# Prompt attention placed inside the sample attention of a decoder trunk, with the sample's turn of probabilities first

## The chip, the cores and the metric

The kernel runs on one core of one Trainium2 chip. The metric is device time in microseconds; the time before is the median of three runs. A profile is one further execution, taken by the hardware profiler. Five engines work side by side: TensorE (PE, with its weight loads as PEld), VectorE (DVE), ScalarE (ACT), GpSimd (POOL) and SyncE (SP). The last two here issue transfers above all; POOL issues the gathers from the paged cache.

## The reference

Two equal layers run over 576 tokens of width 1024: 512 tokens of one prompt and 64 of eight sample sequences, 8 tokens each, whose past of 4096 tokens lies in a paged cache. One layer is:

```
z        = x @ w_in        # pool 256 | q-latent 384 | kv-latent 256 | rope-key 32 | u 256 | v 256 | 3 gates x 1024
branch A = multi-scale causal pooling of z              -> w_pool_out
branch B = latent attention, 8 heads, latent 256 + rotary key 32 -> w_mla_out
branch C = spatial gating MLP in chunks of 128           -> w_gmlp_out
x <- LN1(ALPHA*x + W_out(sum_i sigmoid(g_i) * branch_i))
x <- LN2(ALPHA*x + ConvGatedFFN(x))
```

Branch B has two parts. `prompt_attend` is causal attention of the 512 prompt tokens over themselves. `sample_attend` lets each sample's 8 tokens attend to its 4096 cached positions and to its own new ones:

```
s = (q_lat . ckv + q_pe . kpe) * MLA_SCALE     # latent 256 and rotary 32, from the cache pages
p = softmax(where(k_pos <= q_pos, s, -inf))
o = p . ckv                                    # then the head's value map w_uv
```

Everything is float32. Large products are made from high and low parts (`three`: high x high, low x high, high x low).

## The kernel before

A layer runs through the input projection, the preparation of the branches, a meeting of all engines (`meet`), the sample attention, the prompt attention, a second meeting, a loop over eight tiles of gates and mix, the output projection with its norm, and the FFN with its norm. Each engine has its own program, and the order within it is written out by hand; semaphores with counted waits tie the programs together. Only buffers shared between stages (one piece of memory under several names) set more order.

The sample attention has 32 units (`NU2`) for one layer; unit u is a quarter of the pages of sample u // 4. A unit's keys arrive by four indirect gathers of 128 rows each, issued by POOL. Three units of four are gathered in a wide form (`RAWF`, 1088 numbers a row, where the keys also lie turned by feature), and every fourth in a narrow form (`RAWT`, 576 numbers a row). TensorE turns the narrow ones' keys itself (`turn_keys`, line 1181), and ScalarE and VectorE copy the turned keys from PSUM (`KT2`). A unit's latent scores are line 1223 (wide) or 1205 (narrow), the rotary ones line 1194, in two halves with a wait between. VectorE finds the maximum (`maximum`), ScalarE the exponentials, TensorE turns the probabilities (`turn_probs`, line 1211) and multiplies them with the values (`values`, line 1238). TensorE always works on the values of unit u - 1 behind the scores of unit u. A gather of unit u waits until the values of unit u - 4 are done (`pv_mm`), since that frees its buffer.

Then prompt keys and values are made from the latents (lines 957 to 959, called by `prompt_keys` and `prompt_values`; the splits of their weights lie in the last two units). The prompt attention follows: 16 prompt units v (4 pairs of heads x 4 tiles of 128 queries, the last query tile first, so 4, 3, 2 and 1 key tiles). `scores` is lines 1343 to 1351, the maxima line 1831, the exponentials line 834, the scaling by the sum line 1851, the turn line 1360, the values line 1371. Scores run two units ahead of turns and three ahead of values. The samples' outputs (line 1320) and values (line 1333) lie in it. ScalarE and VectorE split the first two weights of the mix loop there (`weight_hi`, `weight_lo`), and behind the second meeting they split X into high and low parts (`XH`, `XL`, lines 526 and 1429). TensorE's gate 0 (line 969) starts on these.

Of the kernel before, what the change touches and what calls it, by code (L numbers as in the profile page):

```python
# [46 lines left out]
NF = 3  # L47
# [47 lines left out]
N_MEET = 2  # L95
# [7 lines left out]
def build(nc, x_t, cache_rows, cache_wide, page_table, branch_in, w_uk, w_ukt, w_uv, state_ffn_t, params,  # L103
          w_units, consts, o_y, o_ckv, o_kpe, o_pool_p, o_pool_s, o_tail, o_gv):
    n_pool = cache_rows.shape[1] // HP
    ctx = ExitStack()
    with ctx:
# [26 lines left out]
        XH = at("XH", [P, DT, T], F32R, r_xs)  # L134
        XL = at("XL", [P, DT, T], F32R, r_xs + DT * TB)
        LSQ = at("LSQ", [P, DT, T], F32, r_xs + DT * TB)
# [16 lines left out]
        CKL = at("CKL", [P, KT, T], F32R, o); o += KT * TB  # L153
        assert o <= r_m + 17 * TB
# [20 lines left out]
        OLS = at("OLS", [P, KT, 512], F32, r_q)  # L175
        WUKT = at("WUKT", [P, 4, KL], F32, r_q + 4096)
        WUV = at("WUV", [P, KT, 512], F32, r_q + 8192)
        QSF = at("QSF", [P, KT, 512], F32, r_q + 12288)
        QSP = at("QSP", [P, 512], F32, r_q + 16384)

        RAWT = at("RAWT", [P, NQ, ROW], F32, r_z + 6 * TB)
        RAWF = [at(f"RAWF{n}", [P, NQ, FROW], F32, o) for n, o in enumerate((r_xs, r_xs + NQ * FROW * 4, r_w))]
        assert 2 * NQ * FROW * 4 <= 2 * DT * TB
        QSR = at("QSR", [P, KT, 512], F32, r_w + NQ * FROW * 4)
        assert NQ * FROW * 4 + 4096 <= 6 * UW * 4
        KT2 = at("KT2", [P, 2, KT, 512], F32, r_z)
        PT = at("PT", [P, 4, P], F32, r_z + 8192)
# [14 lines left out]
        o = r_xs  # L202
        VT8 = at("VT8", [P, 4, 512], F32, o); o += 8192
        PP = at("PP", [P, 6, SEQ], F32, o); o += 12288
        KNH = at("KNH", [P, 4, SEQ], F32R, o); o += 8192
        KNL = at("KNL", [P, 4, SEQ], F32R, o); o += 8192
        WUKH = at("WUKH", [P, KT, 512], F32R, r_xs)
        WUKL = at("WUKL", [P, KT, 512], F32R, r_xs + 4096)
        WUVH = at("WUVH", [P, KT, 512], F32R, r_xs + 8192)
        WUVL = at("WUVL", [P, KT, 512], F32R, r_xs + 12288)  # L210
        assert o <= r_xs + 2 * DT * TB
        WUK2 = at("WUK2", [P, KT, 512], F32, r_q + 4096)
        PTB8 = at("PTB8", [P, 2, 2, SEQ], F32, r_q)
        MAX = at("MAX", [P, 2, 16, 2], F32, r_t + 4096)
        SUM = at("SUM", [P, 2, 16, 2], F32, r_t + 4096 + 256)
# [1936 lines left out]
```

## Time and profile before

| | us |
|---|---|
| median of three runs | 2258.89 |
| lowest, highest | 2256.39, 2262.33 |
| profiled execution, its own time | 2261.12 |
| its span | 2259.3 |

In the profile TensorE is busy for 2162.2 us (96% of the span), VectorE for 1201.4 (53%), ScalarE for 832.9 (37%), POOL for 402.8 (18%). The mean granted clock of TensorE is 0.982 of full speed. Busy shares mix stages with different limits, and TensorE's busy time contains short waits inside a group. So the chain of waits is the view to begin with: it is followed back from the last instruction, each step to what released it. Its share is 77% for TensorE, 9% VectorE and 4% DMA. A window on it shows one stage.

The page's transfers: 125.85 MB came through the queue of the gathers, 164.80 MB through that of the weights. Columns of the rows below are start and length in us unless said otherwise; "x16" is the number of instructions in a group, and the brackets hold the idle time of the engine before it and what ended it.

### The profile page before, as it was taken

The page shows a single profiled execution, that of the slowest core. Times are in us where ns is not written, and L with a number is a line of the kernel's source. Part 1 is how long each engine was busy: PE and PEld are TensorE (multiplying, and loading weights), DVE is VectorE, ACT ScalarE, POOL GpSimd, SP SyncE. Part 2 cuts the span into 40 slices and gives each one's busy share as a digit, 9 for nine tenths or more (in the row PEclk, how much of TensorE's full clock was granted, in tenths as well). Part 3 has the DMA queues.
Part 4 walks back from the last instruction along what each step waited for, and adds up shares of the span by engine and source line. Part 5 has one row for each costly group of instructions (what it writes and reads, how often), then busy time and mean ns, then how long its engine had stood idle before and what let it go on. Part 6 is the DMA issues. An engine that isn't in the chain of part 4 may idle for free.

```text
span 2259.3 us, 43333 instructions
## 1 busy us (share of the span) xinstructions
PE 2162.2 (96%) x17502; PEld 1936.7 (86%) x17502; DVE 1201.4 (53%) x2030; ACT 832.9 (37%) x1548; POOL 402.8 (18%) x403
## 2 busy tenths in 40 slices
PE   8989999999998999999999899999999999999998
PEld 8865556899998999999999655568999989999997
DVE  4743336533378762566667322375333777626665
ACT  4323334433345431333443232344223454313334
POOL 0036640000034000000340466300000340000002
PEclk9989999999999999999999899999999999999999
DMA  7159971022242232224432699611222422222252
GB/s 245 65 179 336 349 276 38 30 92 80 98 155 88 90 101 79 74 74 161 134 124 73 231 344 325 222 39 47 84 78 99 156 95 92 96 75 75 83 185 76
DMA packets 83023, 301.79 MB, mean 134 GB/s; under 512 B 10384, under 2 KB 15376, under 8 KB 82768
## 3 DMA queue, kind: packets, MB, share of 16 engines
q1 hardware_dynamic: 45360, 164.80, 22.0%
q0 software_dynamic: 32768, 125.85, 15.7%
q10 hardware_dynamic: 4768, 9.37, 1.2%
q8 instruction: 90, 1.47, 0.3%
q14 instruction: 37, 0.30, 0.0%
HBM read 294.02 MB, written 4.90 MB: 132 GB/s over the span
## 4 chain that ended last, share of the span: by engine, by line
PE 77%; DVE 9%; DMA 4%; issue 3%; ACT 3%; POOL 2%; DVEq 1%; POOLq 1%; SPq 0%; ACTq 0%
PE PS L969 60%; DMA m_RAWF<-in_cache_wide,m_IDXS 3%; PE PS L1238 3%; PE PS L1223 3%; DVE m_WL L1429 2%; POOL m_RAWF L512 2%; PE PS L1194 1%; PE PS L1181 1%; PE PS L1205 1%; ACT m_WH L526 1%; PE PS L1211 1%; DVE m_X L1463 1%; DVE m_XL L1474 1%; PE PS L1000 1%; DVE m_MAX L1831 1%
## 5 line engine op out<-in xcount | busy, mean ns | idle before, releaser
L969 PE MATMUL PS<-m_XH,m_WH 128*128 128x288 f32 x2560 | 735.5, 299 | 32.6 <-DVE m_WL L1429 18.2
L969 PE MATMUL PS<-m_XL,m_WH 128*128 128x288 f32 x2560 | 726.4, 296 | 0.0
L969 PE MATMUL PS<-m_XH,m_WL 128*128 128x288 f32 x2560 | 584.8, 298 | 0.0
L969 PEld LDWEIGHTS PS<-m_XH,m_WH 128*128 128x128 f32 x2560 | 485.9, 190 | 39.3 <-DVE m_WL L1429 21.0
L1429 DVE TENSOR_TENSOR m_WL<-m_WS,m_WH 128x1024 fp32r<-128x1024 f32 (+2 forms) x284 | 369.1, 1302 | 236.4 <-ACT m_WH L526 226.5
L969 PEld LDWEIGHTS PS<-m_XL,m_WH 128*128 128x128 f32 x2560 | 486.5, 190 | 0.8
L526 ACT ACTIVATE m_WH<-m_WS 128x1024 fp32r<-128x1024 f32 (+2 forms) x284 | 315.2, 1113 | 299.9 <-PE PS L969 284.5
L969 PEld LDWEIGHTS PS<-m_XH,m_WL 128*128 128x128 f32 x2560 | 424.9, 190 | 0.0
L463 POOL TENSOR_TENSOR m_XS<-m_X 128x288 f32<-128x288 f32 x8 | 10.6, 1325 | 1321.5 <-DVE m_X L1483 1320.5
L969 PE MATMUL PS<-m_HH,m_WH 128*128 128x288 f32 x704 | 205.6, 299 | 8.1 <-DVE m_WL L1429 7.6
L512 POOL DMA_INDIRECT m_RAWF<-in_cache_wide,m_IDXS x192 | 182.1, 948 | 140.9 <-issue 86.4
L969 PE MATMUL PS<-m_HL,m_WH 128*128 128x288 f32 x704 | 203.9, 297 | 0.0
L969 PE MATMUL PS<-m_HH,m_WL 128*128 128x288 f32 x704 | 180.9, 298 | 0.0
L1753 DVE TENSOR_SCALAR_CACHE_REDUCE PS<-PS,m_NMX 128x512 f32<-128x512 f32 x64 | 48.5, 758 | 176.5 <-PE PS L1194 147.7
L969 PEld LDWEIGHTS PS<-m_HH,m_WH 128*128 128x128 f32 x704 | 133.9, 190 | 9.2 <-DVE m_WL L1429 8.1
L969 PEld LDWEIGHTS PS<-m_HL,m_WH 128*128 128x128 f32 x704 | 134.1, 191 | 0.2
L1223 PE MATMUL PS<-m_RAWF,m_QSF 64*64 64x256 f32 x768 | 117.3, 401 | 10.2 <-DMA m_RAWF<-in_cache_wide,m_IDXS 10.1
L969 PEld LDWEIGHTS PS<-m_HH,m_WL 128*128 128x128 f32 x704 | 124.1, 190 | 0.0
L1930 DVE TENSOR_SCALAR m_CC<-m_EB,m_PARS 128x592 f32<-128x592 f32 x88 | 51.9, 590 | 123.7 <-ACT m_EB L526 123.6
L1223 PE MATMUL PS<-m_RAWF,m_QSR 64*64 64x256 f32 x768 | 116.7, 401 | 0.0
L512 POOL DMA_INDIRECT m_RAWT<-in_cache_rows,m_IDXS x64 | 61.7, 964 | 231.9 <-issue 142.3
L875 ACT ACTIVATE m_SIG<-PS 128x576 f32<-128x576 f32 x48 | 31.4, 654 | 180.5 <-PE PS L969 180.5
(284 smaller groups left out, 3313.8 us busy)
## 6 DMA issues: line engine op xcount, KB each, us to landing
m_WS<-in_w_units SPq DMA_DIRECT2D x232, 512.0 KB
m_WS<-in_w_units SPq DMA_DIRECT2D x48, 704.0 KB
m_RAWF<-in_cache_wide,m_IDXS POOLq DMA_INDIRECT x192, 6.5
m_WS<-in_w_units SPq DMA_DIRECT2D x4, 576.0 KB
out_y<-m_X SPq DMA_DIRECT2D x8, 288.0 KB, 2.2
m_BRI<-in_branch_in ACTq DMA_DIRECT2D x2, 760.0 KB, 5.5
m_CST<-in_consts SPq DMA_DIRECT2D x1, 1426.5 KB, 9.9
m_X<-in_x_t SPq DMA_DIRECT2D x4, 288.0 KB, 5.5
```

What stands on the lines that cost most here:

```text
L512: pool.indirect_dma_start(raw_of(u)[:, q, :], None, source.rearrange("l n c -> (l n) c"), bass.IndirectOffsetOnAxis(ap=IDXS[:, l, g:g + 1] ...
L526: return nc.scalar.activation(out, in_, ACT.Copy)
L875: nc.scalar.activation(h2(SIG[:, g, :]), pair(g % 2), ACT.Sigmoid)\
L969: mm = pe.matmul(out(half), w(part, k), x(k)[:, half_of(half)], start=(k == 0 and part == 0 and x is xh), stop=(k == last and part == 1))
L1000: mm = pe.matmul(PS[:, bank + h, 0:HT], C["ones"], x[:, h * HT:(h + 1) * HT], start=(k == 0), stop=(k == len(tiles) - 1))
L1181: mm = pe.transpose(PS[:, 2 + 2 * half + ct, (2 * c + j) * P:(2 * c + j + 1) * P], raw_of(u)[:, 2 * half + c, at0:at0 + P], ident)
L1194: mm = pe.matmul(out[:, :, j, :], QSP[rows, rows_of], raw_of(u)[rows, c::2, 2 * KL:ROW], start=start, stop=stop)
L1223: pe.matmul(PS[64 * c:64 * c + 64, score_bank(u) + h, 0:256], weights, raw_of(u)[rows, c::2, at0:at0 + P], start=(g == 0), stop=False)
L1238: mm = pe.matmul(PS[64 * c:64 * c + 64, 7, 0:KL], PT[:, a, 64 * c:64 * c + 64], raw_of(u)[:, 2 * (a // 2) + c, j * KL:(j + 1) * KL], start ...
L1429: return dve.tensor_tensor(out, x, hi.bitcast(F32), ALU.subtract)
L1753: dve.tensor_scalar(s0, s0, -SCALE, NMX[:, b, j:j + 1], ALU.mult, ALU.min, accum_out=NMX[:, b, j + 1:j + 2]).then_inc(S["s_max"], 1)
L1930: dve.tensor_scalar(cc, e[:, 2:CV], tap(2), PARS[:, bass.ds(l * NPAR + C_CB + c, 1)], ALU.mult, ALU.add)
```

## The change

Every unit is gathered in the wide form into four equal buffers (`RAW`), and the narrow copy of the cache is no longer an input. One of the buffers lies where X was. X therefore is read back before the mix loop: from the input in layer 0, from a copy in DRAM (`x_save`, written by a POOL transfer at the end of layer 0) in layer 1. The first gather of a layer is issued before its input projection, the second when the query weights are through, the third and fourth at the meeting.

The prompt's keys and values are made right after the meeting. The prompt attention is no stage of its own: an even unit u carries the scores of prompt unit v = u // 2, an odd one its turn and its values. In both, the turn of the sample probabilities of unit u - 1 stands ahead of the prompt's piece. The rotary scores have one form with 64 rows and two masked queries (`QSPZ0`, `QSPZ1`) in place of two halves with a wait between. The second meeting is gone, the first tile of the mix loop is written out on its own, and the samples' merge, outputs and values are placed in it.

```
-                for u in range(1, NU2):
-                    landed(u)
-                    if u % 4 == 0:
-                        rope_scores(u, 0, start=True)
-                        turn_keys(u, 0)
...
-                        scores_by_feature(u, (2, 3))
-                        rope_scores(u, 1, stop=True).then_inc(S["s_mm"], 1)
-                    values(u - 1)
...
+                for u in range(NU2):
+                    v = u // 2
                     pe.wait_ge(S[f"g_landed{u % 4}"], 16 * NQ * landings(l, u))
...
+                    latent_scores(u, (0, 1))
+                    if u >= 1:
+                        turn_probs(u - 1)
+                    if u % 2 == 0:
+                        prompt_scores(v)
                     else:
...
+                        turn_prompt_probs(v)
+                    latent_scores(u, (2, 3))
+                    rotary_scores(u)
+                    if u >= 1:
+                        values(u - 1)
+                    if u % 2 == 1:
+                        prompt_weighted(v)
                 turn_probs(NU2 - 1)
...
                 values(NU2 - 1)
```

The new pieces on TensorE that the loop calls:

```
+                def rotary_scores(u):
+                    rows_of = slice(u // 4 * 64, (u // 4 + 1) * 64)
+                    for j in range(2):
+                        for c in range(2):
+                            for h in range(2):
+                                rows = slice(64 * h, 64 * h + 64)
...
+                                mm = pe.matmul(out[:, :, j, :], QSP[j][rows, rows_of], raw_of(u)[rows, c::2, 2 * KL:ROW],
+                                               start=False, stop=(j == 1))
+                    mm.then_inc(S["s_mm"], 1)
...
+                def prompt_scores(v):
...
+                        pe.wait_ge(S["yb_lo"], l * 17 + v)
+                        pe.wait_ge(S["a_pt1"], l * 16 + v)
+                    out = [PS[:, 4 + e, :] for e in range(2)]
...
+                def turn_prompt_probs(v):
+                    for e in range(2):
+                        pe.wait_ge(S["a_scaled"], l * 32 + 2 * v + e + 1)
+                        for k in range(prompt_unit(v)[1] + 1):
+                            mm = pe.transpose(PS[:, 4 + e, k * P:(k + 1) * P], PP[:, e, k * P:(k + 1) * P], ident)
+                        mm.then_inc(S["a_turned"], 1)
...
+                def prompt_weighted(v):
+                    i, qt, q = prompt_unit(v)
+                    for e in range(2):
+                        pe.wait_ge(S[f"a_pt{e}"], l * 16 + v + 1)
```

VectorE's loop, the query's two masked copies, ScalarE's end of the loop, and the waits of SP and POOL:

```
-                dve.tensor_copy(QSP[:, :].rearrange("p (b h t) -> p h b t", b=DB, h=HEADS),
...
+                for j in range(2):
+                    dve.tensor_scalar(QSP[j][:, :].rearrange("p (b h t) -> p h b t", b=DB, h=HEADS),
...
+                for u in range(NU2):
+                    v = u // 2
+                    if u % 2 == 0:
+                        maxima(v)
+                        maximum(u)
+                        scale(v)
+                        if u >= 1:
+                            accumulate(u - 1)
+                    else:
+                        first_head(v)
+                        maximum(u)
+                        accumulate(u - 1)
+                        weighted_lo(v)
...
+                weight_hi(l * NU + U_MIX)
+                act.wait_ge(S["pv_mm"], CREDIT["pv_mm"] + l * NU2 + NU2 - 1)
+                for k in range(3):
+                    rows_hi(k)
                 probs(NU2 - 1)
...
+                weight_hi(l * NU + U_MIX + 1)
+                act.wait_ge(S["pv_mm"], CREDIT["pv_mm"] + l * NU2 + NU2)
+                for k in range(3, DT):
+                    rows_hi(k)
...
+                sp.wait_ge(S["pv_mm"], CREDIT["pv_mm"] + l * NU2 + 29)
                 past(sp)
...
+                for c in range(4):
+                    k = slice(2 * c, 2 * c + 2)
+                    sp.dma_start(X[:, k, :], (x_save if l else x_t)[:, k, :]).then_inc(S[f"x_in{c}"], 16)
...
+                    if u >= 4:
+                        pool.wait_ge(S["pv_mm"], CREDIT["pv_mm"] + l * NU2 + u - 3)
...
-                    source = cache_wide if u % 4 else cache_rows
```

TensorE in one unit of the sample attention, in the order of its program. `m_RAWF` (before) and `m_RAW` (after) are gathered keys, `m_QSF` and `m_QSR` the latent queries, `m_QSP` and `m_QSPZ` the rotary ones, `m_PRB` the sample's probabilities; before:

```order
L1211 MATMUL PS<-m_CST,m_PRB 128x128 [waits s_s_exp]
L1211 MATMUL PS<-m_CST,m_PRB 128x128 x3
L1223 MATMUL PS<-m_RAWF_89,m_QSF 64x256
...
L1194 MATMUL PS<-m_RAWF_89,m_QSP 64x2x64 [waits s_even_mm]
L1194 MATMUL PS<-m_RAWF_89,m_QSP 64x2x64 x3
L1238 MATMUL PS<-m_RAWF_88,m_PT 64x256 [waits s_o_acc,s_pt_ev]
L1238 MATMUL PS<-m_RAWF_88,m_PT 64x256 x7
```

The same place of an even unit after, with the prompt's scores (`m_KNH`, `m_KNL`, `m_KPF` are prompt keys):

```order
L1247 MATMUL PS<-m_CST,m_PRB 128x128 [waits s_s_exp]
L1247 MATMUL PS<-m_CST,m_PRB 128x128 x3
L1272 MATMUL PS<-m_KNH,m_QNH 128x384 [waits s_a_pt1,s_yb_lo]
L1272 MATMUL PS<-m_KNH,m_QNH 128x384
L1274 MATMUL PS<-m_KNH,m_QNL 128x384 x2
L1276 MATMUL PS<-m_KNL,m_QNH 128x384 x2
L1278 MATMUL PS<-m_KPF,m_QPE 128x384 x2
L1280 MATMUL PS<-m_CST 128x128 x2
L1227 MATMUL PS<-m_RAW_91,m_QSF 64x256
...
L1238 MATMUL PS<-m_RAW_91,m_QSPZ_87 64x2x64 x4
L1238 MATMUL PS<-m_RAW_91,m_QSPZ_66 64x2x64 x4
L1256 MATMUL PS<-m_RAW_90,m_PT 64x256 [waits s_o_acc,s_pt_ev]
```

Ten matmuls of the prompt stand between the turn and the second half of the unit's latent scores, and the rotary scores run without the wait on `s_even_mm`.

VectorE in the prompt attention before; `m_MAX` and `m_SUM` are a prompt unit's maxima and sums, `m_PP` its probabilities, `m_PTB` the turned ones:

```order
L1831 TENSOR_REDUCE m_MAX<-PS 128x2 [waits s_a_s_mm]
L1833 TENSOR_SCALAR m_MAX<-m_MAX 128x2
L1842 COPY m_PTB_115<-PS 128x384 [waits s_a_pv,s_a_turned]
L1849 RECIPROCAL m_SUM<-m_SUM 128x1 [waits s_a_exp]
L1851 TENSOR_SCALAR m_PP<-m_PP,m_SUM 128x128
```

VectorE after, over an even and an odd unit; `m_NMX`, `m_LR` and `m_OAC` are the sample's running maxima, sums and outputs:

```order
L1759 TENSOR_REDUCE m_MAX<-PS 128x2 [waits s_a_s_mm]
L1761 TENSOR_SCALAR m_MAX<-m_MAX 128x2
L1742 TENSOR_SCALAR PS,m_NMX<-PS,m_NMX 128x2x256 [waits s_s_mm]
L1769 RECIPROCAL m_SUM<-m_SUM 128x1 [waits s_a_exp]
L1771 TENSOR_SCALAR m_PP<-m_PP,m_SUM 128x384
L1769 RECIPROCAL m_SUM<-m_SUM 128x1 [waits s_a_exp]
L1771 TENSOR_SCALAR m_PP<-m_PP,m_SUM 128x384
L1751 SCALAR_TENSOR_TENSOR m_LR<-m_LR,m_AL,m_SU 128x1 [waits s_o_acc,s_pv_mm,s_s_exp]
L1753 SCALAR_TENSOR_TENSOR m_OAC<-m_OAC,m_AL,PS 128x256
L1778 COPY m_PTB_96<-PS 128x384 [waits s_a_pv,s_a_turned]
L1742 TENSOR_SCALAR PS,m_NMX<-PS,m_NMX 128x2x256 [waits s_s_mm]
```

The sample's maximum (line 1742) now stands between a prompt unit's maxima and its scalings, and the copy of turned probabilities ahead of the next maximum.

POOL at the start of a layer before, the gathers of units 0 to 3 and 4:

```order
L512 DMA m_RAWT<-in_cache_rows,m_IDXS 128x576 [waits s_yc,s_pv_mm]
L512 DMA m_RAWT<-in_cache_rows,m_IDXS 128x576 x3
L512 DMA m_RAWF_88<-in_cache_wide,m_IDXS 128x1088 [waits s_pv_mm,s_met_dve,s_met_pe,s_met_act]
...
L512 DMA m_RAWF_90<-in_cache_wide,m_IDXS 128x1088 [waits s_s_mm,s_pv_mm]
L512 DMA m_RAWF_90<-in_cache_wide,m_IDXS 128x1088 x3
L512 DMA m_RAWT<-in_cache_rows,m_IDXS 128x576 [waits s_pv_mm]
```

POOL after, the same units:

```order
L523 DMA m_RAW_89<-in_cache_wide,m_IDXS 128x1088 [waits s_mask,s_n_lo]
L523 DMA m_RAW_89<-in_cache_wide,m_IDXS 128x1088 x3
L523 DMA m_RAW_90<-in_cache_wide,m_IDXS 128x1088 [waits s_mm_done0,s_w_lo]
L523 DMA m_RAW_90<-in_cache_wide,m_IDXS 128x1088 x3
L523 DMA m_RAW_91<-in_cache_wide,m_IDXS 128x1088 [waits s_met_dve,s_met_pe,s_met_act]
L523 DMA m_RAW_91<-in_cache_wide,m_IDXS 128x1088 x3
L523 DMA m_RAW_92<-in_cache_wide,m_IDXS 128x1088 x4
L523 DMA m_RAW_89<-in_cache_wide,m_IDXS 128x1088 [waits s_pv_mm]
```

Two units are gathered ahead of the meeting in place of one, and all have 1088 numbers a row.

## Rows read from the trace of the kernel before

**Rows 1.** Chain of waits, layer 0: start, length, what ended last.

```profile
136.82 1.07 PE PS L1171 x4
...
143.48 1.90 PE PS L1181 x8
...
151.60 1.94 PE PS L1257 x8
...
169.00 0.59 PE PS L1211 x4
169.59 1.02 PE PS L1223 x16
170.99 1.88 PE PS L1238 x16
...
344.52 1.88 PE PS L1238 x16
...
417.56 42.47 PE PS L969 x300
```

**Rows 2.** Busy time by stretches: PE, PEld, DVE, ACT, POOL, clock, DMA share, GB/s.

```profile
137.00:157.00 20.00, 17.29 (x112) 12.86 (x112) 8.58 (x24) 5.09 (x15) 11.20 (x12) 0.75 0.88 314
...
217.00:237.00 20.00, 19.58 (x230) 11.63 (x228) 6.48 (x16) 6.42 (x16) 13.28 (x14) 1.00 0.98 358
...
297.00:317.00 20.00, 18.86 (x236) 10.65 (x228) 5.51 (x15) 5.63 (x14) 12.95 (x14) 1.00 0.90 306
```

**Rows 3.** Chain of waits, layer 1, one gather after a unit's values.

```profile
1367.26 0.76 issue
...
1371.78 7.99 DMA m_RAWF<-in_cache_wide,m_IDXS
```

**Rows 4.** Timeline of all engines before the meeting: the query's rotary copy.

```profile
135.85 0.68 DVE L1720 COPY m_QSP<-PS 128x512 f32<-128x512 f32 x1
```

**Rows 5.** Timeline at the end of the sample attention.

```profile
345.05 0.71 ACT L815 ACTIVATE m_KPZ<-m_Z,m_CST 128x512 f32<-128x512 f32 x1
...
351.69 0.39 PE L958 MATMUL PS<-m_WUVL,m_CKH 128*128 128x512 f32 x1
...
351.92 0.39 PE L959 MATMUL PS<-m_WUVH,m_CKL 128*128 128x512 f32 x1
```

**Rows 6.** Timeline of TensorE, first units of the prompt attention.

```profile
353.04 0.50 PE L1343 MATMUL PS<-m_KNH,m_QNH 64*128 64x512 f32 x2 [0.73 <-issue]
...
355.43 0.44 PE L1343 MATMUL PS<-m_KNH,m_QNH 64*128 64x384 f32 x2
...
357.35 3.68 PE L1320 MATMUL PS<-m_DG,m_OAC 128*128 128x64 f32 x32
360.96 0.39 PE L1343 MATMUL PS<-m_KNH,m_QNH 64*128 64x256 f32 x2
...
362.58 1.20 PE L1333 MATMUL PS<-m_OLS,m_WUV 128*64 128x64 f32 x32
363.71 1.10 PE L1360 MATMUL PS<-m_CST,m_PP 128*128 128x128 f32 x8
...
367.04 1.09 PE L1371 MATMUL PS<-m_PTB,m_VT 128*64 128x128 f32 x16
```

**Rows 7.** Timeline of all engines, one prompt unit with four key tiles.

```profile
385.50 1.23 DVE L1831 TENSOR_REDUCE m_MAX<-PS 128x2 f32<-128x1024 f32 x1 [1.16 <-PE PS L1351]
...
388.35 1.05 ACT L526 ACTIVATE m_WH<-m_WS 128x1024 fp32r<-128x1024 f32 x1
...
388.73 0.49 DVE L1851 TENSOR_SCALAR m_PP<-m_PP,m_SUM 128x512 f32<-128x512 f32 x1
...
391.19 1.22 DVE L1429 TENSOR_TENSOR m_WL<-m_WS,m_WH 128x1024 fp32r<-128x1024 f32 x1
```

**Rows 8.** Timeline of all engines, X split into parts behind the second meeting.

```profile
415.94 4.70 ACT L526 ACTIVATE m_XH<-m_X 128x576 fp32r<-128x576 f32 x8 [0.57 <-DVEq L344]
416.65 4.77 DVE L1429 TENSOR_TENSOR m_XL<-m_X,m_XH 128x576 fp32r<-128x576 f32 x7 [0.96 <-ACT m_XH L526]
```

More of the change, by code:

```diff
@@ L46 @@
 NU2 = DB * NG // NQ
-NF = 3
 HP = P // 2
@@ L873, in _, with mix_tile @@
+                def mix_tile(i, first=False):
                     for g in range(3):
@@ new lines, in _ @@
+                prompt_values(0, 4)
+                prompt_values(1, 5)
+                pe.wait_ge(S["in_pt"], l + 1)
+                for t in range(4):
+                    mm = pe.matmul(PS[:, 7 - t // 2, t % 2 * KL:(t % 2 + 1) * KL], PT[0:NS, t, :], VN[:, :], start=True, stop=True)
+                mm.then_inc(S["in_pv"], 1)
+                pe.wait_ge(S["kn_lo"], l * 4 + 3)
+                prompt_values(2, 2)
+                pe.wait_ge(S["kn_lo"], l * 4 + 4)
+                prompt_values(3, 3)
@@ new lines, in latent_scores @@
+                def latent_scores(u, groups):
+                    rows_of = slice(u // 4 * 64, (u // 4 + 1) * 64)
+                    for g in groups:
+                        for c in range(2):
+                            for h in range(2):
+                                rows = slice(64 * h, 64 * h + 64)
+                                weights = (QSF if g % 2 == h else QSR)[rows, g // 2, rows_of]
+                                at0 = KEYS_AT + g * P
+                                pe.matmul(PS[64 * c:64 * c + 64, score_bank(u) + h, 0:256], weights,
+                                          raw_of(u)[rows, c::2, at0:at0 + P], start=(g == 0), stop=False)
@@ L1376, in _, with mix_tile @@
-                for u in range(19):
-                    if u < 16:
-                        scores(u)
-                    if u == 1:
-                        sample_outputs()
-                    if u == 2:
-                        sample_values()
-                    if 2 <= u < 18:
-                        turn_probs(u - 2)
-                    if u >= 3:
-                        values(u - 3)
-                meet(pe, "met_pe", l, 1)
-                with pe.Fori(0, DT) as i:
+                def mix_tile(i, first=False):
@@ L1393, in _ @@
                         tile_of(l, u + g, g % 2, m + g // 2, g % 2, DT, of(XH), of(XL),
-                                parts="xr_lo", before=l * DT)
+                                parts="xr_lo", before=l * DT, among=(0, swap_sums) if first and g == 1 else None)
+                        if first and g == 1:
+                            sample_outputs()
+                        if first and g == 2:
+                            sample_values()
                     pe.wait_ge(S["y_lo"], l + 1)
@@ L1907, in _ @@
                     weight_lo_in_loop(u + 5, 1)
+                mix_tile(0, first=True)
+                with dve.Fori(1, DT) as i:
+                    mix_tile(i)
                 for u in (2, 3):
```

665 lines of the change are left out of this document (292 added, 373 removed).

## The prediction

> **What bounds the kernel now.** I read four views in this order: the chain of waits over one layer's attention, the table of busy time by stretches, the chain again in the second layer for the gathers, and last the timeline of single engines for durations.
>
> The chain of the first layer [rows 1] shows TensorE's own matmuls as what ends last nearly everywhere. Three stretches matter. From 136.82 to 346.40 (344.52 + 1.88) stands the sample attention: 32 units of 512 cached keys, each with scores, a turn of its probabilities and values. From there to 417.56 stands the prompt attention with its keys and values, 71.2 us. At 417.56 the first gate tile begins. Together that is 280.7 us a layer, and only this stretch is touched.
>
> The prompt part is not full of work: its matmuls are some 52 us (below) beside 11 us of keys and values and 5 of the samples' outputs, and the chain there shows maxima on VectorE between them. The sample part waits for something else. In the stretches [rows 2] the queue moved 358 GB/s at a share of 0.98 in one window and 306 at 0.90 in another, so transfers are close behind TensorE. The gather's own chain [rows 3] is: values of a unit end at 1367.26, the gather of the unit four later is issued and lands at 1371.78 + 7.99 = 1379.77, 12.5 us later.
>
> **The change, term by term (per layer, against these 280.7 us).**
>
> *Before the meeting.* The query's rotary part is now written twice, masked, instead of once. That is one more copy like the one of 0.68 us [rows 4], directly in VectorE's way to the meeting. ScalarE makes the second masked rotary key earlier, 0.71 us [rows 5], also ahead of work that the meeting waits for. Both are taken in full: +1.4. Their lower bound is 0, if the other engine is later.
>
> *Preparation after the meeting.* The samples' own scores stay (136.82 to 143.48, 6.7 us) [rows 1]. The prompt's keys and values come here: 4 blocks each, 6 matmuls a block, 48 in all, 0.23 us from start to start (351.69 to 351.92) [rows 5], 11.0 us. Turn and values of the samples' own part cost 0.6 and 1.9 us (151.60). For the wait on the split weights I put 0.5, from one VectorE operation of that size, and 1.5 because the granted clock of this stretch was 0.75 [rows 2]: a part of the matmuls will run at 1.2 GHz. Sum 22.2. The splitting of these weights no longer stands at the loop's end, where it was hidden.
>
> *The loop.* All units now have the wide form, so the turning of keys on TensorE and its two copies of PSUM go. A unit costs 16 latent matmuls twice at 1.02 (169.59), the turn 0.59 (169.00 to 169.59), rotary scores, and values 1.88 [rows 1]. The new rotary form (8 matmuls of 64 rows with no wait between its halves) isn't in the trace. Its bounds are 0.51, half of the 16 latent ones, and 0.76, two halves of 0.38 (170.61 to 170.99); I take 0.60. So 5.11 a unit, 163.5 for 32; the bounds move that by -3 and +5.
>
> Into every second unit go the scores of one prompt unit, into the other its turn and values. Scores, start to start [rows 6]: 2.39 for four key tiles (353.04 to 355.43), 1.92 for three, 1.62 for two (360.96 to 362.58), and 1.62 for one, as two are computed there. That is 7.55 for a pair of heads. Turns: 20 at 1.10/8 = 0.137, 2.75. Values: 40 at 1.09/16 = 0.068, 2.73. So 13.0 a pair and 52.1 for four. The loop has 215.6 us of TensorE's work. The last turn and values (2.5) fall behind it, so 213.1 up to the end of its last prompt values.
>
> *What covers the waits there.* The prompt's probabilities are ready 389.22 - 385.50 = 3.7 us after VectorE began the maxima [rows 7] (maxima, exponentials on ScalarE, two scalings). They now also pass the sample's maximum on VectorE, but between the scores and the turn TensorE has two latent halves, rotary and values, over 5 us. So that wait closes. The sample's probabilities are turned one latent half and one values block after their scores, 2.9 us as before; the turn stands ahead of the prompt pieces, so TensorE stops there if the chain over VectorE and ScalarE is longer than that, and prompt work does not cover it. On POOL, a unit issues four gathers, some 5.5 us (the 4.52 before the landing in [rows 3] holds the issue of three) against 6.7 of a mean unit.
>
> *The transfers.* Each unit moves 4 x 128 x 1088 x 4 B = 2.23 MB. In 6.74 us (215.6/32) that asks for 331 GB/s, under the 358 of the busiest window [rows 2]. A gather may be issued two units ahead: 12.4 us for two units with one key tile, 14.7 with four, against the 12.5 above. It is just enough, and no more.
>
> *The tail.* TensorE's gate 0 has 48 matmuls at 0.12, 5.8 us. It now finds only three rows of X ready, since the other rows lie where unit 31's data is. ScalarE must split a weight (1.05) [rows 7] and three rows (0.59 each, 4.70/8) [rows 8] before it copies the last turned probabilities (0.6); values take 1.88 and end at +5.6. VectorE then has the last accumulation (1.2), five low parts at 0.68 [rows 8] and a weight's at 1.22 [rows 7], to about +11.4; with the last matmuls gate 0 ends near +12.7. So +6.9 against its 5.8. It could be 3 (the last turned probabilities copied before the weight) or 10 (X lands late). The samples' outputs and values, 3.6 (357.35 to 360.96) and 1.1 [rows 6], move into the first mix tile, +4.8. For their waits 0.5.
>
> Sum: 1.4 + 22.2 + 213.1 + 6.9 + 4.8 + 0.5 = 248.9, 31.8 less than 280.7. For waits that I can't see in the loop (turns of samples, two-unit gathers at 12.4) I take 2.9, between 0 and 8: 28.9 a layer, 57.8 for two. The profiled execution took 2261.1 us, its span 2259.3; 2261.1 - 57.8 = 2203.3. The median is 2.2 below the profiled run: **2201**.
>
> **Rivals.**
>
> *Transfers pace the loop.* Before, the queue made 358 in one window but 306 GB/s in another of the same loop [rows 2]. At 306 a unit takes 7.28 us, 233.0 for 32: +17.4, less the 2.9 already allowed: +14.5 a layer, about **2230**. For it speaks that four units now ask for 8.91 MB where three wide ones and a narrow one (128 x 576 x 4 B a gather, 1.18 MB) asked for 7.86; against, that the low window held waits on free buffers, so it is no limit of the queue.
>
> *VectorE holds up the issue of gathers.* The scalings of prompt probabilities (0.49 each [rows 7], SBUF to SBUF) used to run after the last gather; now two stand in every second unit. If POOL can't issue a gather beside them, the four of two such units, 2 us, are added to a chain of 12.5 that has nothing to spare, of which half shows in every fourth unit: +8 a layer, about **2217**. The trace before has no such pair side by side, so it says nothing for or against.
> The Trainium skill (SBUF — State Buffer, section "Who interferes with whom") states this as a rule: VectorE in a two-port mode, which a tensor_scalar can enter, holds a pair of ports that GpSimd needs, and the later one waits in full. No run so far shows it here.
>
> *The gain is lost at both ends.* X (2.36 MB) is read back, 6.6 us at 358 GB/s, behind the last gathers, and two early gathers (4.46 MB, 12.5 us) stand among the weights of the input projection. If both delay TensorE in full, with the two waits of the save and the reload (some 5 us), 24 a layer go: about **2250**. Against it: early gathers have the whole projection to land.
>
> *Slower: the gather chain sets the loop.* A buffer is refilled only after its values, so four units can't be faster than the chain (T) plus the two units around it, near 13.5 us; 32 units take 8 x (T + 13.5). It decides from T = 13.5 on (215.6/8 less 13.5), and the loop eats the whole gain at T = 17.1. At T = 19, since all buffers queue behind each other, it is +44 less 29: 15 a layer slower, about **2290**. For it: T is 12.5 in a loop that was already short of data, and every gather is the larger kind. Against it: the queue had 0.98 share with T no longer than that.
>
> **Chances.** Forecast 0.62, transfers 0.20, issue held up 0.06, ends 0.06, gather chain 0.06. The forecast's own range is 2187 to 2213 (allowance 0 to 8, tail 3 to 10, rotary). The range goes to 2184 and, over the transfers' case, to 2238. What a measurement can tell from no change is 0.3%, 6.8 us: faster is under 2252.1. The forecast, both middle rivals and a half of the ends give 0.89 for faster, 0.04 for same, and the gather chain with a part of the ends 0.07 for slower.
>
> **What would show it.** In the profile after: from the first of the samples' own scores to the loop's first latent matmul about 22 us; one unit without a gap near 5.1 plus its prompt piece (7.5 with four key tiles); the loop near 213 to 219; in the stretches 330 GB/s or a little over, and TensorE busy in full. If transfers pace, the chain of waits names the gathers at nearly every unit and the rate stays near 306. If VectorE holds up the issue, the gaps between POOL's gathers grow from 0.3 us at the scalings. Wrong in the tail: gate 0 ends much later than 12.7 us after the loop's last prompt values, with X's landing as the releaser. The whole forecast is wrong if the loop takes over 235 us, or if the projection before it becomes longer by more than 2 us.

## The result and the profile after

The changed kernel takes 2184.38 us (median of 8 runs, 2175.78 to 2186.0) against 2256.34 for the kernel before on the same chip. The ratio is 0.9672, with a 95% interval from 0.9655 to 0.9689: 72 us faster. The forecast was 58 us faster and 2201 us. Direction and mechanism hold, the size does not: the median lies at the very edge of the range (2184) and below the forecast's own (2187 to 2213), and the gain is a quarter larger than forecast.

The first line of the page after (its span is 2174.3 us). TensorE has 75 us less of busy time than the page of before states, and the same number of instructions:

```profile
PE 2087.3 (96%) x17502; PEld 1910.9 (88%) x17502; DVE 1185.5 (55%) x2004; ACT 802.5 (37%) x1502; POOL 401.5 (18%) x404
```

The chain of waits after, layer 0, from the samples' own scores (line 1181) into the loop (start, length, what ended last; it answers to [rows 1]):

```profile
136.86 1.09 PE PS L1181 x4
...
167.70 0.87 PE PS L1287 x8
...
169.60 0.44 PE PS L1238 x16
...
171.92 0.87 PE PS L1296 x16
```

Line 1238 is the new rotary form, 0.44 us for a unit. Lines 1287 and 1296 are a prompt unit's turn and values with four key tiles, 0.87 each, where the rows of before had 1.10 and 1.09 [rows 6]. The same chain further on, at each pair of heads' first turn, and then at the loop's end:

```profile
219.32 0.87 PE PS L1287 x8
...
270.93 0.87 PE PS L1287 x8
...
360.62 7.28 DMA m_WS<-in_w_units
368.36 1.81 ACT m_XS L540 x3
370.72 1.95 PE PS L1256 x16
372.66 6.74 PE PS L979 x48
```

A group of eight units takes 51.6 us (219.32 to 270.93), and 51.7 the next time. From 159 to 367 TensorE has three waits (what waited, for what; us in total, times, longest): for the gather of the last unit, for the exponentials in the second unit, and for the prompt's values in the first:

```profile
PE PS L1227 <- DMA m_RAW<-in_cache_wide,m_IDXS: 1.9, 1, 1.9
PE PS L1247 <- ACT m_AL L808: 1.6, 1, 1.6
PE PS L1272 <- DVE m_VT L1736: 0.4, 1, 0.4
```

TensorE's timeline has the first latent matmul of the loop, and at its end the last turn and the wait for its copy:

```profile
159.15 0.43 PE L1227 MATMUL PS<-m_RAW,m_QSF 64*64 64x256 f32 x1
...
367.13 0.66 PE L1247 MATMUL PS<-m_CST,m_PRB 128*128 128x128 f32 x4
370.72 1.95 PE L1256 MATMUL PS<-m_RAW,m_PT 128*64 128x256 f32 x16 [2.94 <-ACT m_PT L540]
```

So the preparation takes 22.3 us (136.86 to 159.15). The loop runs from there to the end of its last prompt values at 367.1, 208.0 us, and gate 0 ends at 379.40, 12.3 after it.

Stretches of the kernel after; the last three columns are granted clock, DMA share and GB/s:

```profile
237.00:257.00 20.00, 20.00 (x264) 13.11 (x264) 8.51 (x29) 7.33 (x23) 11.31 (x12) 1.00 0.98 359
...
377.00:397.00 20.00, 20.00 (x180) 19.59 (x178) 8.63 (x16) 9.31 (x11) 0.00 (x0) 1.00 0.26 80
```

TensorE is busy in full, and gate 0 runs at the full 2.4 GHz (granted clock 1.00). In the kernel before it did not. The same view of that kernel, around its gate 0 (from 417.56, [rows 1]):

```profile
400.00:417.00 17.00, 14.24 (x136) 9.90 (x134) 12.13 (x38) 9.05 (x31) 0.00 (x0) 0.99 0.00 1
417.00:424.00 7.00, 6.44 (x28) 6.47 (x29) 6.32 (x9) 6.98 (x10) 0.00 (x0) 0.53 0.00 0
```

TensorE had gaps in the prompt attention's last 17 us (busy for 14.24) and waited 2.5 for X; then it ran at 1.2 GHz for about 6 us. Its matmuls of that time start 0.24 apart, later ones 0.13:

```profile
417.94 0.45 PE L969 MATMUL PS<-m_XL,m_WH 128*128 128x288 f32 x1
418.18 0.45 PE L969 MATMUL PS<-m_XH,m_WH 128*128 128x288 f32 x1
...
423.65 0.30 PE L969 MATMUL PS<-m_XL,m_WH 128*128 128x288 f32 x1
423.78 0.30 PE L969 MATMUL PS<-m_XH,m_WH 128*128 128x288 f32 x1
```

With 24 of 48 at the lower clock, gate 0 took 5.9 + 24 x 0.132 = 9.1 us before, not the 5.8 of the forecast. In the three other layers traced of the kernel before it took 7.8 to 8.0.

The changed kernel has a gap of its own there, the 2.94 us ahead of the last sample values. In the layer shown the clock held, and these values took 1.95. In the five other layers traced of this kernel the gap was 2.9 to 4.1, the clock fell, and they took 3.1 to 3.6. The same place in the third trace (timeline, then the stretch with the clock in the third column from the end):

```profile
370.54 3.61 PE L1256 MATMUL PS<-m_RAW,m_PT 128*64 128x256 f32 x16 [2.94 <-ACT m_PT L540]
```

```profile
370.00:374.00 4.00, 3.46 (x16) 1.72 (x16) 1.55 (x3) 1.43 (x3) 0.00 (x0) 0.57 0.44 131
```

So part of the lower clock has moved from gate 0 to the last values, and the first trace's layer 0 does not show it.

### The profile page after: what moved, and what is told of

It is laid out like the page before. It is cut to its first block, busy times and chain, and to the rows that moved or that the text cites. A ratio compares the mean times of both kernels' runs of the same rounds, so it can differ in the third digit from the quotient of the medians.

```text
span 2174.3 us, 43156 instructions
## 1 busy us (share of the span) xinstructions
PE 2087.3 (96%) x17502; PEld 1910.9 (88%) x17502; DVE 1185.5 (55%) x2004; ACT 802.5 (37%) x1502; POOL 401.5 (18%) x404
## 4 chain that ended last, share of the span: by engine, by line
PE 86%; DVE 7%; ACT 3%; DMA 2%; issue 1%; DVEq 0%; SPq 0%; ACTq 0%
PE PS L979 63%; PE PS L1227 6%; PE PS L1256 5%; DMA m_WS<-in_w_units 2%; DVE m_WL L1399 2%; PE PS L1247 2%; PE PS L1238 1%; PE PS L1280 1%; ACT m_WH L540 1%; DVE m_X L1433 1%; DVE m_XS L1444 1%; PE PS L1278 1%; PE PS L1287 1%; PE PS L1296 1%; PE PS L1010 1%
## 5 line engine op out<-in xcount | busy, mean ns | idle before, releaser
L979 PE MATMUL PS<-m_XS,m_WH 128*128 128x288 f32 x5120 | 921.2, 297 | 28.7 <-DVE m_WL L1399 19.0
L979 PEld LDWEIGHTS PS<-m_XS,m_WH 128*128 128x128 f32 x5120 | 767.2, 190 | 37.1 <-DVE m_WL L1399 22.2
L979 PE MATMUL PS<-m_XS,m_WL 128*128 128x288 f32 x2560 | 583.5, 297 | 0.0
L979 PEld LDWEIGHTS PS<-m_XS,m_WL 128*128 128x128 f32 x2560 | 423.9, 189 | 0.0
L523 POOL DMA_INDIRECT m_RAW<-in_cache_wide,m_IDXS x256 | 243.2, 950 | 429.9 <-PE PS L1256 137.8
L1227 PE MATMUL PS<-m_RAW,m_QSF 64*64 64x256 f32 x1024 | 140.0, 389 | 1.9 <-DMA m_RAW<-in_cache_wide,m_IDXS 1.9
L1227 PE MATMUL PS<-m_RAW,m_QSR 64*64 64x256 f32 x1024 | 138.3, 389 | 0.0
L1256 PE MATMUL PS<-m_RAW,m_PT 128*64 128x256 f32 x1024 | 125.8, 388 | 6.8 <-ACT m_PT L540 6.8
L1256 PEld LDWEIGHTS PS<-m_RAW,m_PT 128*64 128x64 f32 x1024 | 68.2, 137 | 46.0 <-issue 11.2
L1227 PEld LDWEIGHTS PS<-m_RAW,m_QSF 64*64 64x64 f32 x1024 | 63.3, 132 | 28.6 <-issue 21.3
L979 PE MATMUL PS<-m_MH,m_WH 128*128 128x288 f32 x256 | 76.6, 299 | 4.7 <-DVE m_WL L1399 4.2
```

The source lines that it names most:

```text
L523: pool.indirect_dma_start(raw_of(u)[:, q, :], None, cache_wide.rearrange("l n c -> (l n) c"), bass.IndirectOffsetOnAxis(ap=IDXS[:, l, g:g ...
L979: mm = pe.matmul(out(half), w(part, k), x(k)[:, half_of(half)], start=(k == 0 and part == 0 and x is xh), stop=(k == last and part == 1))
L1227: pe.matmul(PS[64 * c:64 * c + 64, score_bank(u) + h, 0:256], weights, raw_of(u)[rows, c::2, at0:at0 + P], start=(g == 0), stop=False)
L1256: mm = pe.matmul(PS[64 * c:64 * c + 64, 7, 0:KL], PT[:, a, 64 * c:64 * c + 64], raw_of(u)[:, 2 * (a // 2) + c, j * KL:(j + 1) * KL], start ...
```

## The experiments

To compare them, one stage is read from each trace: from the first of the samples' own scores to the first branch product of the first mix tile (first starts of the matmuls on `m_CKS` and on `m_YBH`), once per layer. All that the change moves lies in it, but for the query's copies ahead of the meeting, X's copy and the early gathers.

| kernel | median us | stage, layer 0 / 1, us |
|---|---|---|
| before, first trace | 2256.34 | 304.1 / 305.2 |
| before, second trace | 2251.99 | 301.6 / 302.4 |
| changed, first trace | 2184.38 | 261.7 / 262.8 |
| changed, again | 2183.53 | 263.3 / 262.9 |
| changed, third (control of the last batch) | 2181.17 | 262.9 / 262.9 |
| turn of sample probabilities behind the prompt's piece | 2180.81 | 261.8 / 260.7 |
| old rotary form | 2208.88 | 275.8 / 274.9 |
| prompt's pieces cut | 2137.52 | 237.6 / 239.1 |
| half of the gathers | 2181.44 | 261.0 / 261.4 |
| both of these | 2113.87 | 227.9 / 228.0 |
| other order at the loop's end | 2178.02 | 260.6 / 260.7 |
| X saved and first gather later | 2178.6 | 263.2 / 263.1 |
| both of these | 2173.78 | 260.3 / 260.4 |

**The changed kernel again**, without an edit.

> The changed kernel as it is, once more, to have a second trace of it and a control on this chip. Theory 1 (the extra gain lies in TensorE's work of the loop, which is the same in every run): 2178 to 2187 us, each group of eight units 51.6 us as in the first trace, and what differs from run to run lies outside the loop, as lower clock in some stretch. Theory 2 (transfers pace the loop and chance decides how well they flow): the groups of eight units differ from run to run by over 0.5 us, and the difference of runs is in the loop.

Measured: 2183.53 us. The stage is 263.3 and 262.9, within 1.6 of the first trace, though this execution's span is 12 us longer (2186.4). Every group of eight units takes 51.6 or 51.7 us, as in the first trace. So most of what differs from run to run lies outside, and the loop is nearly the same each time: theory 1. The last control says the same:

> The changed kernel as it is, on the same chip as the two others: 2180 to 2186 us, with 105 us from the last product of layer 0 to the layer 1 latent split.

Measured: 2181.17 us, stage 262.9 twice, groups of eight units 51.6, and 107.1 us for that stretch.

**The kernel before again**, without an edit.

> The kernel before once more, for a second trace. In its first trace the stretch from the samples' own scores to the second mix tile took 304 us a layer, 42 more than in the changed kernel, 84 in all, but the medians differ by only 68 to 72. Theory 1: the old loop's length changes from run to run, since it waits for gathers, and its first trace caught a long one: now 296 to 301 us a layer. Theory 2: the stretch is 304 again, and what differs lies outside it (clock in the FFN, the first loads).

Measured: 2251.99 us, stage 301.6 and 302.4. Neither theory in full: the stage was 2.5 to 2.8 shorter a layer than in the first trace, and the rest of the kernel 5 us shorter too. The first trace of before was a long one, that of the changed kernel a short one (2176.2 against a median of 2184.4); this is why two profiles differ by 85 us and the medians by 72.

**The turn of sample probabilities behind the prompt's piece**, on TensorE:

```
-                    if u >= 1:
-                        turn_probs(u - 1)
                     if u % 2 == 0:
                         prompt_scores(v)
                     else:
                         turn_prompt_probs(v)
+                    if u >= 1:
+                        turn_probs(u - 1)
```

> The turn of sample probabilities moved behind the prompt's piece in every unit, on TensorE alone. Theory 1: behind the later turn there are still 1.46 us of latent and rotary scores ahead of the values, and the copy of the turned probabilities takes about 0.6, so nothing waits: within 3 us of the control. Rival: the copy on ScalarE meets the prompt's exponentials or the second copy, and the values wait 0.3 to 1 us in each unit: 10 to 30 us a layer slower, 2205 to 2245 us.

Measured: 2180.81 us against 2183.53 for the changed kernel in the same batch, ranges overlapping. Theory 1: nothing waits for it. The loop even gets a little shorter, 51.0 to 51.3 us a group of eight units in place of 51.6, and the stage 1.5 a layer. The chain of this kernel, an odd unit (line 1287 the prompt's turn, 1247 the sample's) and the end of the prompt's scores in an even one:

```profile
219.16 1.02 PE PS L1227 x16
220.18 1.02 PE PS L1287 x8
221.21 0.44 PE PS L1247 x4
221.65 1.02 PE PS L1227 x16
...
1306.48 0.64 PE PS L1280 x4
1307.12 0.44 PE PS L1247 x4
```

In the odd unit the prompt's turn now takes 1.02 and the sample's 0.44, where it was 0.87 and 0.59: 1.46 in sum both times. Whichever follows the matmuls of line 1227 pays 0.15 more; these have the form 64 x 64 (64*64 in the profile: rows and columns of TensorE's array that one of them takes). The other, which follows a turn of its own form, 128 x 128, does not pay. In the even unit the sample's turn follows line 1280, also 128 x 128, and pays nothing: this is the 0.6 a group. The kernel before has the same price in its chain, in a unit where the sample's turn stands between two turns of keys (line 1181), all 128 x 128, the first of them behind rotary scores of 32 x 64:

```profile
173.25 1.02 PE PS L1181 x8
174.27 0.44 PE PS L1211 x4
174.71 0.87 PE PS L1181 x8
```

This is also why my rows were too dear: the prompt turn and the values that I read [rows 6] each stood behind matmuls of another form and took 1.03 and 1.02 to the next start, and their busy lengths of 1.10 and 1.09 reach into what follows. In the loop they follow a turn and values of their own form. The 0.87 for eight turns behind another turn already stood in the trace of before.

**The old rotary form** in the changed kernel:

```
+                    if half == 1:
+                        pe.wait_ge(S["even_mm"], l * NU2 + u + 1)
...
-                                rows = slice(64 * h, 64 * h + 64)
+                                rows = slice(64 * h + 32 * j, 64 * h + 32 * j + 32)
...
-                    latent_scores(u, (0, 1))
+                    latent_scores(u, (0,))
+                    rotary_scores(u, 0)
+                    latent_scores(u, (1,))
```

> The rotary scores as before the change: two halves of four matmuls with 32 rows, the first between the latent halves and the second at the end, with a wait between. Theory 1 (TensorE's work sets the loop): two halves cost 0.38 each as in the trace before, against 0.44 for the eight new ones, so 0.32 a unit, 10 us a layer, about 2204 us. Rival (transfers set the loop): the extra work disappears in waits for gathers, within 4 us of the control.

Measured: 2208.88 us, 25 slower than the control, stage 12.6 longer a layer than the mean of the changed kernel. Theory 1, and more than it said. One unit of its chain (line 1240 is the rotary part):

```profile
236.00 0.59 PE PS L1227 x8
236.59 0.38 PE PS L1240 x8
236.97 0.59 PE PS L1227 x8
237.56 0.58 PE PS L1249 x4
...
238.80 1.02 PE PS L1227 x16
239.82 0.38 PE PS L1240 x8
240.20 1.88 PE PS L1258 x16
```

Its TensorE work is 5.42 us, and 4.95 in the changed kernel: 0.32 for the rotary halves and 0.16 for the latent scores, which are cut in one place more. Groups of eight units take 55.4 us, not 51.6, 15.3 for 32 units. The stage shows 3 less: no unit waits for a gather here, and the second unit's wait for its exponentials is 0.9, not 1.6; the rest is not traced. A third of the whole gain thus hangs on the form of the rotary scores, with the wait and the cut in the latent scores that the old form brings.

**The prompt's pieces cut** on all engines:

```
-                        pe.matmul(out[e][:, 0:n], QNH[half[e], i, q], KNH[half[e], i, 0:n], start=True, stop=False)
...
-                        mm = pe.matmul(out[e][:, q], ident, C["cmask"], start=False, stop=True)
+                        mm = pe.matmul(out[e][:, 0:P], ident, C["cmask"], start=True, stop=True)
...
-                        for k in range(prompt_unit(v)[1] + 1):
+                        for k in range(1):
...
-                    n = prompt_unit(v)[2].stop
+                    n = P
```

> The prompt's pieces in the loop cut to two small matmuls for scores, two turns and two value matmuls a prompt unit, with the other engines' work on 128 keys alone; this leaves the prompt attention out, and shows what the loop costs without it. If only TensorE's work counted: 32 x 4.95 + 16 x 0.6 = 168 us for the loop, 38 less a layer, about 2108 us. If the transfers' rate is the floor: 71.3 MB at 350 to 358 GB/s is 199 to 204 us, so only 2 to 7 less a layer, 2170 to 2180 us. If the chain from a unit's values to the landing of the gather four later sets it: 8 x (12.5 + 2 x 5.25) = 184 us, 22 less a layer, about 2140 us.

Measured: 2137.52 us, stage 24.4 shorter a layer (262.7, the mean of the three traces as it is, to 238.3). That falls on the third case (22) and refutes the second: the transfers flow faster than I had taken for their ceiling. Two stretches (last columns clock, share, GB/s) and a gather in the chain:

```profile
197.00:217.00 20.00, 19.09 (x254) 12.40 (x250) 7.93 (x29) 7.53 (x24) 13.19 (x14) 1.00 1.01 399
...
237.00:257.00 20.00, 18.79 (x250) 12.16 (x246) 8.22 (x29) 7.65 (x26) 13.06 (x14) 1.00 1.02 411
```

```profile
175.47 0.76 issue
...
179.98 7.15 DMA m_RAW<-in_cache_wide,m_IDXS
```

The queue moves 399 and 411 GB/s where the changed kernel has 359 at nearly the same share. A share of 0.98 is thus no sign of a full queue, and 358 [rows 2] was what the loop asked for, not what the queue can move. Whether rate or chain sets the end here stays open: 31 units take 173.2 us (161.50 to 334.65), so 32 would take some 179; 71.3 MB at 400 GB/s are 178 us, and the chain of 11.7 us (175.47 to 187.13) gives 8 x (11.7 + 10.8) = 180.

**Half of the gathers**, with the rest as changed (the counts that are waited for follow):

```
-                    for q in range(NQ):
+                    for q in range(NQ if u < 4 else 2):
```

> Of each unit from the fifth on only two of the four gathers are made, so half of the keys are those of an earlier unit; this leaves out half of the cache reads. Theory 1 (transfers are hidden in the changed loop but for its last unit): only the 1.9 us wait of the last unit and some of the wait for the first mix weight go, 2 to 5 us a layer, 2173 to 2180 us. Rival (the loop is at the transfers' limit and TensorE's work hides it by chance in part): groups of eight units get shorter than 51.6, over 8 us less a layer, below 2167 us.

Measured: 2181.44 us, stage 1.5 shorter a layer, groups of eight units unchanged at 51.6 (221.32 to 272.93). A stretch, then two groups in the chain, and the last values of the layer:

```profile
237.00:257.00 20.00, 20.00 (x264) 13.38 (x262) 7.76 (x24) 7.33 (x23) 5.66 (x6) 1.00 0.61 195
```

```profile
221.32 0.87 PE PS L1287 x8
...
272.93 0.87 PE PS L1287 x8
...
370.72 3.37 PE PS L1256 x16
```

With 195 GB/s in place of 359 in this window the loop is as long as before. So the gathers do not pace it, against the first rival of the prediction. The gain is below the 2 to 5 us of theory 1. There was less to win than the first trace shows: of the six layers traced of the changed kernel only three wait for the last gather (1.9, 1.0 and 0.9 us). And the last values took 3.37 us here, at a granted clock of 0.79 from 368 to 376, as they took 3.1 to 3.6 in five of those six layers.

**Both: prompt cut and half of the gathers.**

> The prompt's pieces cut as in the run without them, and two of four gathers left out, so neither prompt attention nor half of the cache reads are there. Without the prompt the loop took 174 us with TensorE's own work at 168 or so. Theory 1 (there the gathers set the end): now 168 or less, and the tail without its wait for the weight: 10 less a layer than without the prompt alone, about 2117 us. Rival (the chain over VectorE and ScalarE to the turn of sample probabilities sets the unit): no shorter than 5.4 a unit, 2130 to 2138 us.

Measured: 2113.87 us, stage 10.4 shorter a layer than without the prompt alone. Theory 1: there the gathers did set the end. With half of them two units take 10.8 us (201.72 to 212.50, with the small prompt pieces), which is TensorE's own work: no gather ends a wait of TensorE in this loop.

**Another order at the loop's end**, on SyncE and ScalarE:

```
                 for c in range(4):
+                    if c == 2:
+                        sp.wait_ge(S["pv_mm"], CREDIT["pv_mm"] + l * NU2 + 30)
+                        past(sp)
+                        fetch(l, U_MIX, W_MIX, D)
...
-                fetch(l, U_MIX, W_MIX, D)
...
+                probs(NU2 - 1)
                 weight_hi(l * NU + U_MIX)
...
-                probs(NU2 - 1)
```

> At the loop's end the second half of X is read back behind the first mix weight in place of ahead of it, and ScalarE copies the last turned probabilities ahead of the weight and the three rows of X. Theory 1: the last unit's gather loses its wait of 1.9 us, the last values start 3 us earlier and the weight lands earlier: the first gate tile ends near 9 us after the loop's last prompt values, not 12.3, so 4 to 5 us a layer less, about 2175 us. Rival: the later rows of X land so late that gate 0 waits for them: within 2 us of the control or slower.

Measured: 2178.02 us, ratio to before 0.9672 (0.9649 to 0.9695), where the changed kernel again had 0.9691 (0.9668 to 0.9714): by the medians alone not clear. The stage is 2.1 shorter a layer, half of theory 1: the last gather landed as late as before, and gate 0 now waits for VectorE's low parts of X (1.0 and 0.5 us in TensorE's timeline), as its chain shows:

```profile
353.57 8.44 DMA m_RAW<-in_cache_wide,m_IDXS
...
367.50 0.60 PE PS L1248 x4
...
373.78 2.00 DVE m_XS L1400 x3
...
377.64 1.85 PE PS L980 x12
```

From the last prompt values (367.5) to gate 0's end (379.49) it takes 12.0, not 9. The changed kernel took 12.3 there in the first trace's layer 0, but 13.9 to 15.0 in its five other layers. TensorE waits 0.7 ahead of the last values here, not 2.9 or more, and they take 1.95 in both layers: these 1.1 to 1.7 us less are the larger part of the 2.1.

**X saved and the first gather later.** In the changed kernel the chain at the turn of layers has one long weight transfer. After, then before:

```profile
1110.64 11.91 DMA m_WS<-in_w_units
```

```profile
1154.63 5.42 DMA m_WS<-in_w_units
```

POOL's timeline has X's copy and the first gather at that very place:

```profile
1109.58 0.61 POOL L534 DMA_DIRECT2D x_save<-m_X  x1 [0.30 <-POOL m_X L487]
1123.21 1.04 POOL L523 DMA_INDIRECT m_RAW<-in_cache_wide,m_IDXS  x1 [13.02 <-DMA x_save<-m_X]
```

So this kernel lets both wait for tiles of the input projection:

```
+                    if u == 0:
+                        pool.wait_ge(S["mm_done0"], CREDIT["mm_done0"] + l * NM + M_IN + 4)
...
+                    pool.wait_ge(S["mm_done0"], CREDIT["mm_done0"] + (l + 1) * NM + M_IN + 3)
                     pool.dma_start(x_save, X[:, :, :]).then_inc(S["x_saved"], 16)
```

> The copy of X to DRAM and the first gather of a layer wait until half of the twelve input tiles are done (after three and four of their six pairs), and change nothing else. Theory 1 (these 4.6 MB delay the weights at the turn of layers, where one weight took 11.9 us to land in the changed kernel and 5.4 before): the stretch from the last product of layer 0 to the layer 1 latent split goes from 105.5 to about 99.5 us, and 1 us in layer 0: 6 to 8 us less than the control, about 2176 us. Rival (that stretch is longer because weight buffers lie elsewhere and wait for other readers): within 2 us of the control.

Measured: 2178.6 us, 2.6 less than its control. The stretch from the last down-projection product of layer 0 to the latent split of layer 1 is 100.4 us (1084.5 to 1184.9), against 99.4 and 99.6 in the two traces of before and 105.0 to 107.1 in seven of changed kernels. The weight lands in 6.25:

```profile
1112.98 6.25 DMA m_WS<-in_w_units
```

So 6 us of the gain had been given back at the turn of layers, as theory 1 said. This kernel moves the copy and the gather together, but the rows above tell them apart: the gather was issued at 1123.21, behind the landing of that weight (1110.64 + 11.91 = 1122.55), so it was X's copy that lay beside it. In the median only 2.6 of them show; runs of this one kernel spread over 6 us (2173.13 to 2179.28) and overlap those of its control.

**Both of the last two edits** in one kernel:

> The same, with the other order at the loop's end (second half of X behind the first mix weight, last turned probabilities first on ScalarE). If both gains are independent: 6 to 8 and 4 to 5 us less than the control, about 2171 us. Rival: the weights that land sooner only wait at the next stage, and no more than the larger of the two remains, about 2176 us.

Measured: 2173.78 us (2168.45 to 2175.42), 7.4 less than its control (2176.86 to 2184.72), ratio to before 0.9654 (0.963 to 0.9679). Stage 2.5 shorter a layer, turn of layers 101.3. The gain is less than the lower sum of the two (10), and all its runs are below all of the control: this version beats both kernels.

## Why the prediction was right in kind and wrong in size

Point by point, layer 0 of the first traces, in us:

| step of the forecast | forecast | measured | all layers traced |
|---|---|---|---|
| before the meeting, added | 1.4 | not seen (latent split to own scores: 30.4 before, 28.7 after) | 29.0 to 30.4 before, 28.6 to 30.9 after |
| preparation, to the loop's first latent matmul | 22.2 | 22.3 | 22.3 to 23.0 |
| loop to its last prompt values, with 2.9 for waits | 216.0 | 208.0 | 206.1 to 208.0 |
| from there to gate 0's end | 12.7 | 12.3 | 12.3 to 15.0 |
| samples' outputs and values in the mix tile | 5.3 | 4.8 | 4.8 |
| gate 0 of the kernel before | 5.8 | 9.1 | 7.8 to 9.1 |
| turn of layers, once | 0 | +6 | +5 to +8 |

- **The loop** is the step that failed, and in it the price of TensorE's work: 213.1 us up to the last prompt values by the forecast, 203.9 measured (4 x 51.6, less the last turn and values, 2.5). A unit took 4.95 us, not 5.11, since the rotary scores took 0.44: below both ends of my bounds (0.51 and 0.76). That is 5.1 us. Turns and values of the prompt cost 0.87 a group of four key tiles, not 1.10 and 1.09, another 4.5: I had divided a busy length that held the change of matmul form. The scores of three key tiles cost 2.01 (174.40 to 176.41), not 1.92, 0.4 the other way.
- **The waits in the loop** were 3.9, for 2.9 allowed. The size was near, but luck had a part in it: they stand at the loop's start and at its last unit, and none where I expected them, at the turns of samples and the gathers between.
- **Gate 0 before** was the second error. No row shows the 0.12 a matmul behind its 5.8 us. At the full clock the matmuls start 0.13 apart, 6.3 for 48, and part of them ran at the lower clock behind the gaps of the prompt attention; that these gaps are why the clock fell was not tested. In layer 0 of these two traces this makes 3.3 us more of gain, in the mean of all layers 2.4.
- **The tail** came out as worked in layer 0 of the first trace: ScalarE's copy of the last probabilities behind a weight and three rows; the last values ended 5.5 us behind the loop, where 5.6 was forecast. In the five other layers it was 1.2 to 2.3 longer than forecast: the last values ran at the lower clock, and in three of these layers the wait ahead of them was 0.9 to 1.1 longer. The forecast had no term for that.
- **The transfers' rival** was wrong in its premise: 306 and 358 GB/s were both what the old loop asked for. Its mechanism is there when TensorE has less to do, as without the prompt.
- **VectorE against POOL's issue**: no sign of it, but hardly a test either. In the loop gathers follow each other with 0.30 between, as before, and an issue takes 950 ns in the mean (948 and 964 before). Of the 224 issues in the two loops of the first trace only two overlap a scaling in time; they took 0.94 and 0.95 us. What such a pair costs where the two meet often stays open.
- **The ends** were a rival of 0.06, and a part of it happened: 6 us at the turn of layers, shown by the kernel with the later copy. In the sum it stood at 0. It also met one of the forecast's own signs of being wrong, a projection longer by more than 2 us, and yet the rest of the forecast did not fall with it.
- **The slower case** did not come near: the group of eight units takes TensorE's time.
- **The sums** hold but for small slips that move nothing: the 5.6 of the tail holds 0.3 for which no row is named, the 14.7 for two units with four key tiles should be 14.8, and the parts of the chance for faster make 0.91, not 0.89.

The stage that is compared above leaves out the 1.4 before the meeting, so its forecast is 28.9 + 1.4 = 30.3 us shorter. In layer 0 of the first two traces it is 42.4 shorter: 8.0 more from the loop, 3.3 from gate 0, 0.4 from the tail and 0.5 from the mix tile, less 0.1 for preparation. Over all traces it is 40.6 shorter (303.3 to 262.7): 9.2 more from the loop, 2.4 from gate 0 and 0.5 from the mix tile, less 0.5 for preparation and 1.4 for the tail. That is 81 for two layers, 75 with the turn of layers. Medians say 68 to 72. The 3 to 7 us between stay open; clock and first loads outside the stage changed from run to run. No run separates what the parts of the change are worth (the prompt's pieces in the loop, the wide form for every unit, the second meeting gone), but for the rotary form.

## What to carry to other kernels

Before a loop of one kind of matmuls takes in another stage's, price each piece from start to start beside neighbours of the same tile form, and leave out the first one behind another form: the switch was paid once here, by whichever stood there. Look for such a place in the trace that you have; this one had it. A DMA share near 1 said here that the queue had work, not that it couldn't move more; halve the bytes to learn whether it paces. And a transfer that is hidden where it is needed can still cost where it is issued: look for what else is late there, here a weight at the turn of layers.

## What was not expected of the hardware

- The first turn of 128 x 128 behind 64 x 64 matmuls took 0.15 us more (0.59 against 0.44, and 1.02 against 0.87), the same for either kind of turn.
- Gathers flowed at 399 and 411 GB/s at a share of 1.01 and 1.02, and at 359 with 0.98: the share hardly tells these apart.
- A copy of 2.36 MB from POOL's queue, issued at 1109.58, was awaited for 13.0 us, and a weight of 0.5 MB beside it took 11.91 instead of 5.42. With the copy later it took 6.25.
- After the same wait of 2.94 us, the last values of a layer took 1.95 us in one trace and 3.61 in another, where the granted clock was 0.57.
